# Final RMSNorm folded into the last down projection of a squared-ReLU MLP

**Profiler page.** How to read it: one execution, slowest core, us unless ns; L and a number is a source line. 1 busy time by engine, 2 the same in 40 slices (tenths; PEclk the granted TensorE clock), 3 DMA queues, 4 the chain that set the end, 5 groups by cost and what they waited for, 6 DMA issues and landing times.

```text
span 1202.4 us, 22286 instructions; the slowest of 8 cores (1194.2 to 1202.4 us)
## 1 busy us (share of the span) xinstructions
PE 1135.3 (94%) x7624; PEld 562.6 (47%) x7624; DVE 501.6 (42%) x878; ACT 503.6 (42%) x692; POOL 242.0 (20%) x268
## 2 busy tenths in 40 slices
PE   3898989999999998998999999999999999999994
PEld 1345555565555554443444444444444444444441
DVE  2545543523221111676222276443334433344456
ACT  3233657878888886334222343111111111111343
POOL 3000000000001000446222103233333223332220
PEclk8889999999999999998999999999999999999998
DMA  7943551211244421201511553030303032130025
GB/s 191 230 122 104 130 134 52 61 47 44 69 90 74 98 45 25 39 2 43 115 27 27 102 187 71 1 71 1 70 1 71 14 57 38 34 71 1 1 88 193
DMA packets 33678, 85.42 MB, mean 71 GB/s; under 512 B 5392, under 2 KB 13680, under 8 KB 30032
## 3 DMA queue, kind: packets, MB, share of 16 engines
q0 software_dynamic: 9776, 45.86, 19.1%
q1 hardware_dynamic: 23504, 38.10, 11.1%
q10 hardware_dynamic: 288, 0.03, 0.0%
HBM read 99.88 MB, written 13.17 MB: 94 GB/s over the span
## 4 chain that ended last, share of the span: by engine, by line
PE 86%; DMA 4%; DVE 4%; ACT 3%; issue 2%; DVEq 0%; SPq 0%; ACTq 0%; POOLq 0%
PE pss L359 86%; ACT PT L363 2%; DMA xres<-xown 1%; DVE hprev L377 1%; DMA xbuf<-xown 1%; DMA QpT<-QT 1%; DMA WV<-wproj 1%; DVE x1T L371 1%; ACT sq L363 0%; DMA out<-ostg 0%; DVE ostg L377 0%; DVE hown L377 0%; DVE yst L371 0%; DVE QT L381 0%; DVE sig L371 0%
## 5 line engine op out<-in xcount | busy, mean ns | idle before, releaser
L363 ACT ACTIVATE PT<-pss 128x1024 bf16<-128x1024 f32 (+1 forms) x288 | 269.7, 974 | 90.0 <-PE pss L359 89.4
L371 DVE TENSOR_TENSOR x1T<-pss,x1T 128x512 f32<-128x512 f32 x256 | 176.3, 691 | 247.6 <-PE pss L359 219.9
L359 PE MATMUL pss<-aT,fdn 128*128 128x512 bf16 x1024 | 226.7, 379 | 0.6 <-DVE x1T L371 0.6
L359 PE MATMUL pss<-h2T,fup 128*128 128x512 bf16 x1024 | 226.2, 379 | 0.0
L363 ACT ACTIVATE rl<-pss 128x512 f32<-128x512 f32 x128 | 76.3, 597 | 333.3 <-PE pss L359 327.6
L371 POOL TENSOR_TENSOR aT<-rl 128x512 bf16<-128x512 f32 x128 | 133.7, 1045 | 265.4 <-ACT rl L363 252.1
L359 PE MATMUL pss<-QpT,KpT 86*128 86x512 bf16 (+3 forms) x640 | 167.7, 348 | 11.8 <-ACT PT L363 8.1
L359 PEld LDWEIGHTS pss<-aT,fdn 128*128 128x128 bf16 x1024 | 100.2, 98 | 121.6 <-issue 1.4
L359 PEld LDWEIGHTS pss<-h2T,fup 128*128 128x128 bf16 x1024 | 100.1, 98 | 120.9
L359 PEld LDWEIGHTS pss<-VP,PT 128*128 128x128 bf16 x2176 | 100.0, 97 | 58.4 <-issue 11.2
L359 PE MATMUL pss<-VP,PT 128*128 128x65 bf16 x2176 | 113.3, 193 | 5.9 <-DVE yst L371 5.5
(11 more groups left out here) (124 smaller groups left out, 1007.9 us busy)
## 6 DMA issues: line engine op xcount, KB each, us to landing
xbuf<-xprev POOLq DMA_DIRECT2D x16, 512.0 KB, 9.2
xres<-xown SPq DMA_DIRECT2D x32, 256.0 KB, 3.8
fup<-w_up POOLq DMA_DIRECT2D x8, 1024.0 KB, 10.5
fdn<-w_down POOLq DMA_DIRECT2D x8, 1024.0 KB, 10.3
out<-ostg SPq DMA_DIRECT2D x32, 256.0 KB, 2.1
xbuf<-xown POOLq DMA_DIRECT2D x12, 512.0 KB, 8.3
scrt<-kst SPq DMA_DIRECT2D x32, 128.0 KB, 2.6
KpT<-scrt SPq DMA_DIRECT2D x8, 512.0 KB, 5.5
```

The lines of the kernel that those rows point to most:

```text
L359: S.op("pe", lambda e, a=(out, lhsT, rhs, start, stop): e.matmul(a[0], a[1], a[2], start=a[3], stop=a[4]), r, w)
L363: S.op("act", lambda e, a=(out, in_, func, scale): e.activation(out=a[0], in_=a[1], func=a[2], scale=a[3]), r, w)
L371: S.op(eng, lambda e, a=(out, in0, in1, op): e.tensor_tensor(a[0], a[1], a[2], a[3]), r, w)
```

**Starting point.**

| what | us |
|---|---|
| median of 3 runs (1212.92 to 1214.08) | 1213.16 |
| profiled execution, its own time | 1203.93 |
| span of its slowest core, core 7 (the cores: 1194.2 to 1202.4) | 1202.4 |
| TensorE busy in the span | 1135.3 (94%) |
| VectorE / ScalarE / Pool busy | 501.6 / 503.6 / 242.0 |
| from 1185 to 1190: TensorE busy, its granted clock | 2.20 of 5.00, 0.81 |
| from 1190 to 1195: TensorE busy, its granted clock | 1.15 of 5.00, 0.84 |
| from 1195 to the end (1202.4): TensorE / VectorE busy | 0.00 / 3.81 |
| one add to `x1T` on VectorE (128x512) / one square on ScalarE | 0.69 / 0.63 |
| one piece on VectorE / Ln / Exp | 0.75 / 0.69 / 0.63 |
| one squaring on Pool (128x512, bf16 from f32) | 1.04 |

**Task.**

```python
x = x + merged @ w_o[l]
h2 = rmsnorm(x, norm2_g[l])
x = x + jnp.square(jax.nn.relu(h2 @ w_up[l])) @ w_down[l]
...
return rmsnorm(x, normf_g)

def rmsnorm(x, g):
    y = xf * lax.rsqrt(jnp.mean(xf * xf, axis=-1, keepdims=True) + EPS)
    return (y * g.astype(jnp.float32)).astype(x.dtype)
```

**Change tried.** The last four steps leave the loop. Their down projection (`down_last`) uses banks 4 to 6 alone, squares each chunk as soon as it is added, and puts the ones matmul of chunk dc-2 behind the four matmuls of chunk dc, into bank 7; `rs_final` gives the last two and then Ln and Exp. For blocks 0 and 1 `rs_final` stands behind the first quarter of the next up projection, and all eight pieces are queued behind that up projection; for block 2 they stand inside the last down projection, half of them split into a scaling on ScalarE and a product on Pool; for block 3, two of eight are split. There are eight staging buffers in place of four.

```diff
-        ostg = [at("ostg%d" % i, 512, F32, OFF_T + 2 * KB * (i + 1)) for i in range(4)]
+        ostg = [at("ostg%d" % i, 512, F32, OFF_T + 2 * KB * (i + 1) if i < 4 else OFF_HP + 2 * KB * (i - 4)) for i in range(8)]
...
-        def ffn_up(n):
+        def ffn_up(n, hook=None):
...
+                if hook is not None and fc == 0:
+                    hook()
...
+        def put(I, kc, split):
+            oi = ocnt[0] % 8
+            ocnt[0] += 1
+            o, oB, xB = ostg[oi], B("ostg%d" % oi), B("x1_%d_%d" % (kc, I))
+            if split:
+                S.op("act", lambda e, a=(o[:], xsl(kc, I), gf(kc)): e.activation(out=a[0], in_=a[1], func=AF.Identity, scale=a[2]), [xB, B("gains")], [oB])
+                tt("pool", o[:], o[:], rs2[:], ALU.mult, [oB, B("rs2")], [oB])
+            else:
+                stt(o[:], xsl(kc, I), gf(kc), rs2[:], ALU.mult, ALU.mult, [xB, B("rs2"), B("gains")], [oB])
+            S.dma("sp", lambda e, a=(out_d[I, :, kc * 512:(kc + 1) * 512], o[:]): e.dma_start(out=a[0], in_=a[1]), [oB], [], oB)
+
+        def ones_pass(kc):
+            mm(ps(7), onesb[:], sq2[:, kc * 512:(kc + 1) * 512], kc == 0, kc == 7, [B("sq2_%d" % kc), B("onesb")], [PB[7]])
+
+        def rs_final():
+            ones_pass(6)
+            ones_pass(7)
+            act(rs2[:], ps(7), AF.Ln, [PB[7], B("epsT")], [B("rs2")], bias=epsT[:, 0:1])
+            act(rs2[:], rs2[:], AF.Exp, [B("rs2")], [B("rs2")], scale=-0.5)
+
+        def down_last(n, hooks):
+            I, a2 = n - 28, n % 2
+            for dc in range(8):
+                pb = 4 + dc % 3
+                for fc in range(4):
+                    mm(ps(pb), fdn[1][:, fc * 1024 + dc * 128:fc * 1024 + (dc + 1) * 128], aT[a2][:, fc * 512:(fc + 1) * 512],
+                       fc == 0, fc == 3, [B("fdn1"), B("aT%d_%d" % (a2, fc))], [PB[pb]])
+                if dc >= 2:
+                    ones_pass(dc - 2)
+                tt("dve", xsl(dc, I), ps(pb), xsl(dc, I), ALU.add, [PB[pb], B("x1_%d_%d" % (dc, I))], [B("x1_%d_%d" % (dc, I))])
+                if dc in hooks:
+                    hooks[dc]()
+                act(sq2[:, dc * 512:(dc + 1) * 512], xsl(dc, I), AF.Square, [B("x1_%d_%d" % (dc, I))], [B("sq2_%d" % dc)], scale=1.0 / 32.0)
...
-        for n in range(NF):
-            if n + 1 < NF:
-                ffn_up(n + 1)
-            rest = final_pieces(n - 29) if n >= 29 else []
-            ffn_down(n, mid=rest[:8])
-            for pc in rest[8:]:
-                pc()
+        for n in range(28):
+            ffn_up(n + 1)
+            ffn_down(n)
             if n % 4 == 3 and n // 4 + 2 < 8:
                 ffn_load(n // 4 + 2)
-            if n >= 28:
-                normA(n - 28)
-        for pc in final_pieces(3):
-            pc()
+        ffn_up(29)
+        down_last(28, {})
+        ffn_up(30, rs_final)
+        for kc in range(8):
+            put(0, kc, False)
+        down_last(29, {})
+        ffn_up(31, rs_final)
+        for kc in range(8):
+            put(1, kc, False)
+        down_last(30, {})
+        hk = {1: rs_final}
         for i in range(4):
+            hk[2 + i] = lambda i=i: (put(2, 2 * i, False), put(2, 2 * i + 1, True))
+        down_last(31, hk)
+        rs_final()
+        for kc in range(8):
+            put(3, kc, kc in (1, 4))
```

More of the change, by code:

```diff
@@ L1127, in build @@
             pc()
-        for n in range(NF):
-            if n + 1 < NF:
-                ffn_up(n + 1)
-            rest = final_pieces(n - 29) if n >= 29 else []
-            ffn_down(n, mid=rest[:8])
-            for pc in rest[8:]:
-                pc()
+        for n in range(28):
+            ffn_up(n + 1)
+            ffn_down(n)
             if n % 4 == 3 and n // 4 + 2 < 8:
                 ffn_load(n // 4 + 2)
-            if n >= 28:
-                normA(n - 28)
-        for pc in final_pieces(3):
-            pc()
-        for i in range(4):
+        ffn_up(29)
[9 more added lines that the diff above has]
+        hk = {1: rs_final}
+        for i in range(4):
+            hk[2 + i] = lambda i=i: (put(2, 2 * i, False), put(2, 2 * i + 1, True))
[3 more added lines that the diff above has]
+            put(3, kc, kc in (1, 4))
+        for i in range(8):
             S.op("sp", None, (), [B("ostg%d" % i)])
```

**Forecast.** TensorE was taken to bound the kernel up to the last down projection, then a serial tail. Gains of 2.7 + 0.5 + 0.7 = 3.9 us (0.32%) gave 1209.3 us, range 1207.0 to 1211.8.

**Outcome.** About level: a run takes 0.34% more time than it did.

The changed kernel took 1216.36 us (median of 10 runs) against 1212.36 us for the kernel before on the same chip: a ratio of 1.0034, 95% interval 1.0020 to 1.0049. The ratio leaves out executions in a slower state of the chip (three of the ten after, one of the ten before), which the medians include. The forecast was 0.32% faster; it became 0.34% slower.

The account below looks back on a forecast made before the run.

Parts of the forecast that it names:

- TensorE's waits roughly cancel: Down projections: the 2.75 us wait before block 2's ones matmuls goes; about 1.1 us of waiting, twice, comes behind queued pieces.
- with two ones matmuls left Ln can start 0.5 us behind the last square: After the last down projection: Ln starts about 0.5 us behind the last square instead of 3.3, some 2.7 us gained.
- the last add comes 0.3 to 0.8 us earlier: Last down projection, an add and a piece per chunk on VectorE: last add 0.3 to 0.8 us earlier than before.
- six pieces on VectorE in place of eight leave a gain of 0.7 us at the end: Output end: six VectorE pieces take 4.2 us in place of 5.83, but DMAs need 5.5, leaving about 0.7 us.
- The way named against the forecast: Four down projections: ones matmuls awaiting add and square hold TensorE another 1.2 us each, about 1214.1 us; chance of slower 0.04.
- ones matmuls at 0.42 us: Behind the last square, kernel before: ones matmuls read as twice the pace of the eight that took 1.89 us.
- TensorE's 1.08 us: Last down projection: TensorE time set against VectorE's 1.4 us for an add and a piece, stated as for four chunks.

**Why the prediction was wrong.**

The main cause of the slowdown is a collision of VectorE and Pool. The pieces of the final norm for row blocks 0 and 1, which read both their tensors from SBUF, were moved from between the adds of a down projection to the up projection ahead of it, where Pool squares the Relu output from SBUF. In each of the two steps three of the eight pieces met a squaring and took 1.52 us in place of 0.75, the eight 7.74 us in place of 5.4; the adds queued behind them, the squares and TensorE came late, TensorE waited 3.22 us, and then the granted clock was 0.56 for 3.85 us on the profiled core. With only the squarings of these two steps moved to ScalarE, the pieces in their new place took 5.39 us, TensorE waited 0.86 us, the clock stayed at 1.00, and the kernel took 1204.92 us against 1208.08 for the kernel before on the same chip: 0.9974 (0.9959 to 0.9989) of its time instead of 1.0034.

The Trainium skill (SBUF — State Buffer, section "Who interferes with whom") states that a VectorE instruction with two SBUF inputs contends with a Pool instruction that reads SBUF. The Trainium skill (same page, section "Summary: rules for kernel authors") states that the second to issue is blocked until the first ends. The traces agree: 1.52 us against 0.75 for the pieces, 1.45 against 1.04 for a squaring, and no lengthening for an add with one operand in PSUM.

Point by point:

- "TensorE's waits roughly cancel" is the step that failed. It set a new wait of TensorE of 1.1 us in each of two steps against an old one of 2.75 us, and priced eight pieces at 0.69 us each from rows where Pool was idle. Its place for the wait and its chain (pieces, add, square, ones matmul) were right: with Pool quiet the wait was 0.86 us. The term lacked the collision, 7.74 - 5.4 = 2.3 us per step, and the clock, which fell behind the wait of 3.2 us in 13 of 16 cases (two waits on eight cores), an estimated 1.3 to 1.7 us each. The last Ln so came 57.9 to 59.9 us behind the first square of block 0, and 51.8 with the collision taken away.
- That with two ones matmuls left Ln can start 0.5 us behind the last square, worth 2.7 us, held in kind. It started 0.73 us behind it on every core, against a median of 3.0 before: 2.3 us. With this part alone, on the kernel before, the gap was 1.01 us, and the total (ratio 0.9996, interval 0.9983 to 1.0010) could not show it.
- That the last add comes 0.3 to 0.8 us earlier was about right once the collision was away: with the squarings off Pool it ended 50.34 us behind the first square of block 0 against a median of 51.18 before, 0.84 us earlier. In the changed kernel it ended 56.5 to 58.4 us behind it, 6.7 us later in the medians.
- That six pieces on VectorE in place of eight leave a gain of 0.7 us at the end failed by the same collision. From the end of Exp to the end took 10.0 us against 9.3 before, because two pieces beside the products on Pool took 1.74 and 1.76 us; with all eight on VectorE it took 9.3. Eight staging buffers show no gain there.
- The way named against the forecast was that ones matmuls, waiting for add and square, hold TensorE by 1.2 us in each of four down projections. It had the place of the wait right, not its size or its reason: TensorE stood there 3.22 us in two of the four, 1.31 us in the last and not over 0.5 us in the first. With the ones matmuls in place and the pieces back between the adds, the loss was gone (1.0003, interval 0.9986 to 1.0020). That it named a slower kernel was luck.
- Two readings slipped, without harm to the sum: ones matmuls at 0.42 us run at about half the pace of those at 0.24, not at twice; and TensorE's 1.08 us is for the four matmuls of one chunk and a ones matmul, not for four chunks.

So the sum was near for the kernel that it had in mind: with the squarings off Pool the ratio of 0.9974 is 3.1 us of the 3.9 that were forecast. From the first square of block 0 to the end that kernel took 2.6 us less than the kernel before (medians): about 2.3 of the gap and 0.8 of the last add, less 0.6 of the end, which grew where it was to shrink by 0.7. How the time behind a wait divides between the wait and the clock is taken from differences between profiles and between cores, not from a run that holds the clock; and why three cores kept the clock at the first of two equal waits and lost it at the second is open.

**What to carry to other kernels.**

Before work is moved to where an engine is idle, look at what Pool and VectorE do at that moment: a VectorE instruction with both tensors in SBUF next to a Pool instruction that reads SBUF took about twice its time here (1.52 us against 0.75), so a duration from a stretch where Pool was idle may not be carried to one where it works. Splitting VectorE work onto Pool has the same price: here it made six pieces (6.08 us) slower than eight (5.39 us). Where adds that free TensorE stand behind such work in a queue, the loss grows down the chain and the clock may add to it.

**What the runs showed that had not been expected.**

Pieces and Pool's squarings lengthened one another by up to a whole instruction (0.75 to 1.52 us, at the end to 1.76), while adds out of PSUM ran beside Pool at their usual 0.69 us. After a wait of 3.2 us the granted clock fell in most cases and not in all: on five cores behind both waits, on three behind the second alone. The last Ln of the changed kernel came 59.2 to 59.9 us behind the first square of block 0 on the five and 57.9 to 58.2 on the three, with the same waits, where without the collision all eight agreed to 0.05 us. The kernel before is not free of it: behind its wait of 2.75 us the clock fell on one core of eight (0.59 for 4.20 us, against 1.00 on the profiled core), and with the sums of block 3 alone spread out, behind the same wait, on four.
